# Three layer norms spread over the last output chunk before them and the first units after them

**Trace summary.** The page is one execution under the profiler, slowest core; times in us unless marked ns, Lnnn a source line. Parts: engine busy times, 40 slices in busy tenths (PEclk is TensorE's granted clock), DMA queues, the critical chain, the costliest instruction groups (busy, mean ns, idle before and its releaser), DMA issues.

```text
span 1589.2 us, 30206 instructions
## 1 busy us (share of the span) xinstructions
PE 1412.3 (89%) x11795; PEld 1290.7 (81%) x11795; DVE 648.8 (41%) x1249; ACT 429.5 (27%) x772; POOL 578.3 (36%) x328
## 2 busy tenths in 40 slices
PE   6999999999779899987777866868999999999588
PEld 6999999999669778964555554857999999999578
DVE  5212222232452146857899131564211221423554
ACT  2222222111222333356544410123222222111231
POOL 6334344443344222312463020445433434433352
PEclk9999999999879999999999967987999999999879
DMA  5499657664504322431399459341655657663111
GB/s 213 120 266 324 222 187 244 228 226 154 178 23 154 122 66 78 154 108 54 109 290 272 144 186 329 137 162 44 216 204 186 220 192 256 230 224 126 50 47 43
DMA packets 102934, 269.71 MB, mean 170 GB/s; under 512 B 44497, under 2 KB 44882, under 8 KB 102328
## 3 DMA queue, kind: packets, MB, share of 16 engines
q1 hardware_dynamic: 98216, 257.44, 48.3%
q0 software_dynamic: 3584, 8.39, 1.8%
q10 hardware_dynamic: 1040, 2.62, 1.1%
HBM read 259.78 MB, written 109.10 MB: 232 GB/s over the span
## 4 chain that ended last, share of the span: by engine, by line
PE 76%; DVE 8%; DMA 5%; SPq 4%; issue 2%; ACT 2%; POOL 1%; DVEq 0%; ACTq 0%; POOLq 0%
PE bank L1318 22%; PE bank L1322 21%; PE bank L1320 21%; DMA cache_a_ring<-in_cache_a 4%; DVE idx_scores L1199 2%; DVE x_new L948 2%; PE bank L1400 1%; PE bank L1456 1%; PE bank L1568 1%; PE bank L1558 1%; PE bank L1737 1%; POOL x_rest L536 1%; PE bank L1580 1%; DMA w_raw<-in_w_w_in 1%; SPq L413 1%
## 5 line engine op out<-in xcount | busy, mean ns | idle before, releaser
L526 POOL TENSOR_TENSOR w_rest<-w_raw,w_high 128x1024 fp32r<-128x1024 f32 (+2 forms) x162 | 423.4, 2614 | 740.3 <-ACT w_high L647 740.3
L1318 PE MATMUL bank<-x_high,w_high 128*128 128x272 f32 x1952 | 422.8, 298 | 49.1 <-POOL x_rest L536 46.9
L1322 PE MATMUL bank<-x_high,w_rest 128*128 128x272 f32 x1952 | 409.9, 292 | 0.0
L1320 PE MATMUL bank<-x_rest,w_high 128*128 128x272 f32 x1952 | 409.1, 292 | 0.0
L647 ACT ACTIVATE w_high<-w_raw 128x1024 fp32r<-128x1024 f32 (+2 forms) x162 | 183.7, 1135 | 821.2 <-PE bank L1322 755.6
L1318 PEld LDWEIGHTS bank<-x_high,w_high 128*128 128x128 f32 x1952 | 310.9, 192 | 76.7 <-issue 58.3
L1320 PEld LDWEIGHTS bank<-x_rest,w_high 128*128 128x128 f32 x1952 | 313.5, 193 | 0.0
L1322 PEld LDWEIGHTS bank<-x_high,w_rest 128*128 128x128 f32 x1952 | 311.0, 193 | 0.0
L888 DVE SCALAR_TENSOR_TENSOR hidden<-silu_gate,bank 128x272 f32<-128x272 f32 x88 | 34.6, 435 | 398.0 <-ACT silu_gate L665 398.0
L1322 PE MATMUL bank<-hidden_high,w_rest 128*128 128x272 f32 x704 | 145.7, 288 | 0.0
L1318 PE MATMUL bank<-hidden_high,w_high 128*128 128x272 f32 x704 | 145.5, 288 | 0.0
(11 more groups left out here) (251 smaller groups left out, 1484.5 us busy)
## 6 DMA issues: line engine op xcount, KB each, us to landing
out_a_sample<-in_cache_a SPq DMA_DIRECT2D x73, 1344.0 KB
w_raw<-in_w_wi SPq DMA_DIRECT2D x88, 512.0 KB, 4.9
cache_a_ring<-in_cache_a SPq DMA_DIRECT2D x112, 384.0 KB, 5.0
w_raw<-in_w_wo SPq DMA_DIRECT2D x32, 704.0 KB, 5.6
w_raw<-in_w_w_in SPq DMA_DIRECT2D x26, 512.0 KB, 3.5
w_raw<-in_w_gate SPq DMA_DIRECT2D x8, 640.0 KB, 4.0
idx_pages_ring<-in_cache_b SPq DMA_DIRECT2D x128, 32.0 KB, 1.8
bias_toeplitz<-rev_bias POOLq DMA_DIRECT2D x32, 128.0 KB, 2.7
```

The lines of the kernel that those rows point to most:

```text
L526: nc.gpsimd.tensor_tensor(WL[:, s, 0:tiles, :], RAW[:, slot, 0:tiles, :], WH[:, s, 0:tiles, :].bitcast(F32), ALU.subtract).then_inc(S["lo_ ...
L1318: mm(banks[n][:, 0:HALF], wh, xh[n], start=start, stop=False)
L1320: mm(banks[n][:, 0:HALF], wh, xl[n], start=False, stop=False)
L1322: last = mm(banks[n][:, 0:HALF], wl, xh[n], start=False, stop=stop)
```

**Old kernel.**

| what | value |
|---|---|
| time, median of 3 runs | 1591.25 us (1590.79 to 1596.38) |
| profiled execution, its time | 1590.83 us |
| its span | 1589.2 us |
| TensorE matmul busy | 1412.3 us (89%) |
| TensorE weight load busy | 1290.7 us (81%) |
| VectorE busy | 648.8 us (41%) |
| GpSimd busy | 578.3 us (36%) |
| ScalarE busy | 429.5 us (27%) |
| TensorE on the chain that ended last | 76% of the span |

**Task.**

```python
def layer_norm(x, g, b):
    xf = x.astype(jnp.float32)
    mu = xf.mean(-1, keepdims=True)
    var = jnp.square(xf - mu).mean(-1, keepdims=True)
    return ((xf - mu) * lax.rsqrt(var + LN_EPS) * g + b).astype(x.dtype)

def swiglu(x, wi, wo):
    gate, up = jnp.split(x @ wi, 2, axis=-1)
    return (jax.nn.silu(gate) * up) @ wo

def pre_mix(x, g, b, wi, wo):
    return layer_norm(ALPHA * x + 0.5 * swiglu(x, wi, wo), g, b)   # then h @ w_in
...
def post_mix(h, o_a, o_b, w_out, g1, b1, g2, b2, wi2, wo2, p, ple_proj, ple_gate):
    ...
    h = layer_norm(ALPHA * h + o, g1, b1)
    h = layer_norm(ALPHA * h + 0.5 * swiglu(h, wi2, wo2), g2, b2)
    return h + (p @ ple_proj) * jax.nn.sigmoid(h @ ple_gate)
```

**Change tried.** In the two MLP output stages and in the w_out stage, GpSimd forms the residual high + rest ahead of the chunk, and VectorE adds it to the chunk as the bank is emptied. The sum over chunks 0 to 5 alone gives a provisional mean (scaled by 8/6), which TensorE makes while the seventh chunk is computed; all chunks are centred on it, squared, and the squares of chunks 0 to 6 gathered (on GpSimd, in the middle norm on TensorE). The last chunk is computed for token half 0 and then for half 1, and so are the first two units of the next stage. When a half of the last chunk is there, TensorE sums squares and the two remaining chunks, with the 272 tokens of the half laid out as 4 groups of 32 partitions by 68 columns; the variance, root and reciprocal are taken on 128x68, and one matmul with a masked copy spreads the result to 128x272 in PSUM. Each chunk half is recentred, scaled, given its affine (ScalarE, then a second ScalarE operation for the high part) and split, 6 chunks of 8 on GpSimd and 2 on VectorE. The old layer_norm functions and the running sum go. The core of the diff:

```diff
+PART = 6
+REST_ON_DVE = (3, 7)
+REST_ON_POOL = (0, 1, 2, 4, 5, 6)
...
+        def rest_done(which, h, k):
+            if k in REST_ON_DVE:
+                return S["x_ready_d"], 4 * which + 2 * h + REST_ON_DVE.index(k) + 1
+            return S["x_ready"], KD + 12 * which + 6 * h + REST_ON_POOL.index(k) + 1
...
+            def residual(which, m):
+                if m == 0 and which != 1:
+                    pool.wait_ge(S["hl_done"], KF * (which // 2 + 1))
+                if m == 4 and which == 2:
+                    pool.wait_ge(S["p_split"], 1)
+                nc.gpsimd.tensor_tensor(Y[:, m, :], XH[:, m, :].bitcast(F32), XL[:, m, :].bitcast(F32), ALU.add
+                                        ).then_inc(S["pre_done"], 1)
...
+            def down_rests(which):
+                u0, nxt = FIRST[("wo1", "", "wo2")[which]], FIRST[("w_in", "", "gate")[which]]
+                for t in range(15):
+                    rest_of(u0 + t)
+                    if 2 <= t < 2 + KD:
+                        residual(which, t - 2)
+                add_square(which, 1)
+                add_square(which, 2)
+                rest_of(u0 + 15)
+                for m in range(3, 7):
+                    add_square(which, m)
+                rest_of(nxt)
+                x_rests(which, 0)
+                rest_of(nxt + 1)
+                x_rests(which, 1)
+                for t in (2, 3):
+                    rest_of(nxt + t)
...
+            def affine(which, h, k):
+                n = 2 * KD * which + KD * h + k + 1
                     act.wait_ge(S["ln_in"], 48)
...
...
+                nc.scalar.activation(half(Y, k, h), half(Y, k, h), ACT.Identity, bias=b, scale=g
+                                     ).then_inc(S["xn_done"], 1)
+                act.wait_ge(S["xn_done"], n)
+                nc.scalar.activation(half(XH, k, h), half(Y, k, h), ACT.Copy).then_inc(S["xh_ln"], 1)
+            def down_stage(which):
...
+                else:
+                    for t in range(2, 15):
+                        high_of(u0 + t)
+                    for m in range(4):
+                        square(which, m)
+                    high_of(u0 + 15)
+                    for m in range(4, 7):
+                        square(which, m)
+                    square_last(which, 0)
+                    deviation(which, 0)
+                    high_of(nxt)
+                    for k in range(4):
+                        affine(which, 0, k)
+                    square_last(which, 1)
+                    high_of(nxt + 1)
+                    for k in range(4, 6):
+                        affine(which, 0, k)
+                    deviation(which, 1)
+                    for k in range(6, KD):
+                        affine(which, 0, k)
+                for k in range(KD):
+                    affine(which, 1, k)
...
+            def evacuate(which, m):
+                u0, per = FIRST[("wo1", "w_out", "wo2")[which]], (2, 1, 2)[which]
+                dve.wait_ge(S["unit_used"], u0 + per * (m + 1))
+                for n in range(2):
+                    last = v.scalar_tensor_tensor(half(Y, m, n), half(Y, m, n), ALPHA, BANK[2 * (m % 2) + n][:, 0:HALF],
+                                                  ALU.mult, ALU.add)
+                return last
+            def part_sum(which):
+                for m in range(PART):
+                    dve.wait_ge(S["pre_done"], KD * which + m + 1)
+                    evacuate(which, m).then_inc(S["y_part"], 1)
+                    dve.wait_ge(S["y_part"], PART * which + m + 1)
+                    for n, (a, b) in enumerate(HALVES):
+                        acc = BANK[6 + n][:, 0:HALF]
+                        if m == 1:
+                            last = v.tensor_tensor(acc, half(Y, 0, n), half(Y, 1, n), ALU.add)
+                        elif m > 1:
+                            last = v.tensor_tensor(SUM[:, a:b] if m == PART - 1 else acc, acc, half(Y, m, n), ALU.add)
+                    if m == PART - 1:
+                        last.then_inc(S["sum_done"], 1)
+                    elif m:
+                        own.done(last)
+            def centre(which):
+                dve.wait_ge(S["mean_ps"], which + 1)
+                dve.wait_ge(S["pre_done"], KD * which + KD)
+                for m in (6, 7):
+                    for n in range(2):
+                        last = v.scalar_tensor_tensor(half(Y, m, n), BANK[4 + n][:, 0:HALF], -PART_SCALE / ALPHA,
+                                                      half(Y, m, n), ALU.mult, ALU.add)
+                own.done(last)
+                for m in range(PART):
+                    for n in range(2):
+                        last = v.scalar_tensor_tensor(half(Y, m, n), BANK[4 + n][:, 0:HALF], -PART_SCALE,
+                                                      half(Y, m, n), ALU.mult, ALU.add)
+                    last.then_inc(S["centred"], 1)
+                evacuate(which, 6).then_inc(S["centred"], 1)
...
+            def variance(which, h):
+                dve.wait_ge(S["stat_ps"], 2 * which + h + 1)
+                bank = BANK[6 + h]
+                mean, power = bank[:, HALF + QUARTER:HALF + 2 * QUARTER], bank[:, HALF:HALF + QUARTER]
+                own.done(v.tensor_copy(STAT[:, h, :], mean))
+                own.done(v.tensor_tensor(STAT[:, h, :], STAT[:, h, :], STAT[:, h, :], ALU.mult))
+                v.scalar_tensor_tensor(STAT[:, h, :], power, LN_EPS, STAT[:, h, :], ALU.add, ALU.subtract
+                                       ).then_inc(S["var_sb"], 1)
+            def inverse(which, h):
+                dve.wait_ge(S["std_sb"], 2 * which + h + 1)
+                own.done(v.reciprocal(STAT[:, h, :], STAT[:, h, :]))
+                a, b = HALVES[h]
+                v.tensor_tensor(SPREAD[which][:, a:b].rearrange("p (g t) -> p g t", g=4), spread(STAT[:, h, :], 1, 4),
+                                spread(GROUP_MASK, 2, QUARTER), ALU.mult).then_inc(S["rsm_done"], 1)
+            def recentre(which, h, k):
+                v.tensor_tensor(half(Y, k, h), half(Y, k, h), BANK[4 + h][:, 0:HALF], ALU.subtract
+                                ).then_inc(S["recentred"], 1)
+            def scale(which, h, k):
+                if k == 0:
+                    dve.wait_ge(S["r_ps"], 2 * which + h + 1)
+                dve.wait_ge(S["recentred"], 2 * KD * which + KD * h + k + 1)
+                v.tensor_tensor(half(Y, k, h), half(Y, k, h), BANK[6 + h][:, 0:HALF], ALU.mult).then_inc(S["zed"], 1)
...
+                part_sum(which)
+                centre(which)
+                evacuate_last(which, 0)
+                variance(which, 0)
+                for k in range(3):
+                    recentre(which, 0, k)
+                inverse(which, 0)
...
+                else:
+                    recentre(which, 0, 3)
+                    for k in range(4):
+                        scale(which, 0, k)
+                        recentre(which, 0, k + 4)
+                    evacuate_last(which, 1)
+                    scale(which, 0, 4)
+                    x_rest(which, 0, 3)
+                    scale(which, 0, 5)
+                    variance(which, 1)
+                    scale(which, 0, 6)
+                    scale(which, 0, 7)
+                    inverse(which, 1)
...
+            def tile_half(bank, s, j, xh, xl, start, stop):
+                wh, wl = WH[:, s, j, :], WL[:, s, j, :]
+                mm(bank[:, 0:HALF], wh, xh, start=start, stop=False)
+                mm(bank[:, 0:HALF], wh, xl, start=False, stop=False)
+                return mm(bank[:, 0:HALF], wl, xh, start=False, stop=stop)
+            def part_mean(which):
+                if which == 0:
+                    pe.wait_ge(S["ones_done"], 1)
+                pe.wait_ge(S["sum_done"], which + 1)
+                for n, (a, b) in enumerate(HALVES):
+                    last = mm(BANK[4 + n][:, 0:HALF], ONES[:], SUM[:, a:b], start=True, stop=True)
+                last.then_inc(S["mean_ps"], 1)
+            def stats(which, h):
+                def quarters(out_at, values, start, stop):
+                    for g in range(4):
+                        a = HALF * h + QUARTER * g
+                        last = mm(BANK[6 + h][32 * g:32 * g + 32, out_at:out_at + QUARTER], ONES[:, 0:32],
+                                  values[:, a:a + QUARTER], start=start, stop=stop, skip_group_check=True)
+                    return last
+                if which == 1:
+                    pe.wait_ge(S["squared"], 7 * which + 7)
+                    for m in range(7):
+                        quarters(HALF, square_slot(which, m), m == 0, False)
+                else:
+                    pe.wait_ge(S["sq_added"], 6 * (which // 2 + 1))
+                    quarters(HALF, SUM[:], True, False)
+                pe.wait_ge(S["centred"], 7 * which + 7)
+                pe.wait_ge(S["y_last"], 2 * which + h + 1)
+                for m in (6, 7):
```

(169 more changed lines are left out.)

159 lines of the change are left out of this document (110 added, 49 removed).

**Forecast.** TensorE was taken to bound the kernel on both sides of each norm; removing 25 + 18 + 25 = 68 us, less 5 us for remaining low clock, gave 1591 - 63 = 1528 us, between 1504 and 1558.

**After the run.** Run time went down by 3.5%.

The changed kernel takes 1535.09 us (median of 4 runs, 1532.84 to 1542.24) against 1591.02 us before, a ratio of 0.9652 with a 95% interval of 0.961 to 0.9694. Its profiled execution took 1532.94 us, with a span of 1531.3 us.

The account below looks back on a forecast made before the run.

Parts of the forecast that it names:

- a norm costs 38.7 us: First norm: 50.7 us of stretch minus 12.0 us of other matmuls, part idle, part matmuls at low granted clock.
- all three are alike: The three norms stall alike, each of two waits standing three times; together they cost about 116 us.
- the sums and squares would go under chunks six and seven: Last chunk's sum, mean, centring and most squares leave the path and run under chunks six and seven.
- half 0's statistics under the last chunk's second half: At each norm, half 0's statistics run under half 1 of the last chunk; no separate size given.
- 14 had been estimated: First and last norms: 14 us left at each, extra matmuls included, so 25 us removed at each.
- the middle norm: Middle norm: 21 us left, 18 us removed, for fewer tiles to hide under and more small matmuls.
- 5 us of low clock: All norms: some low clock remains after the shorter stalls, put at 5 us in all.
- few matmuls of the last chunk to hide under: Middle norm: its last chunk has 8 tiles instead of 22 to hide under, one reason for 21 us left.
- 40 small matmuls for the statistics of each half: Middle norm: statistics take 40 small matmuls per half, the other reason for 21 us left.
- The pace of the rests: Chain per half: rests of 0.85 us; six rests and a weight split make GpSimd some 8 us, so units wait.

**Why the forecast held, and where it missed.**

**The outcome and its main cause.** The kernel went from 1591.02 to 1535.09 us because the norms' statistics now run under matmuls, above all because the mean is formed before the last chunk. Prices are read from three norm stretches, each from the emptying of the sixth chunk before a norm to the third unit or hidden chunk behind it (for the last norm, to the end), in one profiled execution of each kernel. Issuing the mean only after the last chunk, with all else kept that doesn't need it, brought the time back to 1597.21 us: 60.5 us in the three stretches, where the whole change had saved 58.8. TensorE's idle time there, 72.8 us before and 26.2 after, was 75.4 us again. Of these, 26.5 us are two waits, one at each outer norm, for GpSimd's six additions of squares, where the kernel before has three; the change hides them under matmuls. So the 60.5 us are the price of the early mean in this arrangement, and what it brings with another way of gathering the squares stays open. The token halves are worth 22.7 us, but only behind an early mean (2.0 us without it), since without the mean half 0 has no statistics to take while half 1 is computed. The layout of the statistics in 128x68 is worth 9.7 us: with 128x272 instead, the kernel took 1546.79 us.

**What was right.** The forecast was 1528 us, between 1504 and 1558, faster with a chance of 0.94. It argued that a norm costs 38.7 us, idle time and slow matmuls together, that all three are alike, that the sums and squares would go under chunks six and seven and half 0's statistics under the last chunk's second half. The stretches bear this out: at the steady pace of 16.5 us for an MLP output chunk and 6.0 us for a unit, the first stretch is worth 33.1 + 18.0 = 51.1 us of its 90.1, which leaves 39.0 for the norm, and 15.6 after the change; 14 had been estimated. At the pace of 6.0 us for an attention output chunk and 12.0 for a hidden chunk, the middle stretch is worth 12.0 + 36.1 = 48.1 us of its 87.4, which leaves 39.3.

**The term that was mis-sized: the middle norm.** It was to save 18 us and saved 13.3, so that about 26 us are left there and not 21 (23.4 and 22.1 us were saved at the outer norms, against 25 each; 5 us of low clock had been allowed for all three together, so 63 were forecast in the stretches and 58.8 came). The forecast had two reasons why the middle norm would keep more: few matmuls of the last chunk to hide under, and 40 small matmuls for the statistics of each half. The first fits: computing both halves together costs only 3.0 us there, against 10.6 and 9.1 at the outer norms. The second is a part: 28 of the 40, which sum the squares, took 1.04 us for one half and 1.82 us for the other at the lower clock, the other twelve 0.44 and 0.30 us. What the sum had no term for is an operation of VectorE that is stretched. The middle norm costs some 10 us more than the first. About half of that is busy time: those small matmuls, and more matmuls at the lower clock (0.91 granted in the stretch, against 0.95). The other half is waits: TensorE was idle for 74.1 - 64.7 = 9.4 us in the middle stretch, against 4.7 in the first, and 3.9 of them were for the masked copy of the reciprocal, whose result is spread to all partitions. On VectorE that copy took 2.39 us, and 0.44 us for the other half. Timeline of the changed kernel at that place:

```profile
1032.19 2.34 POOL L546 TENSOR_TENSOR w_rest<-w_raw,w_high 128x1024 fp32r<-128x1024 f32 x1 [12.11 <-ACT w_high L709]
...
1032.43 2.39 DVE L1079 TENSOR_TENSOR rstd_mid<-stat,consts_sb 128x272 f32<-128x272 f32 x1
...
1034.88 1.26 PE L1603 MATMUL bank<-rstd_mid,ones 128*128 128x272 f32 x2 [3.88 <-DVE rstd_mid L1079]
...
1041.77 0.44 DVE L1079 TENSOR_TENSOR rstd_mid<-stat,consts_sb 128x272 f32<-128x272 f32 x1
```

GpSimd's weight split had started 0.24 us earlier, and the copy, which reads two operands in SBUF, ended only after it. The change had moved this weight split, which ran under the last chunk before, to just where the chain runs. The changed kernel and the three with the halves, the early mean or both undone make this copy 24 times: the 10 copies that start with a weight split under way take 2.39 to 3.15 us, the other 14 take 0.44. An estimate from these lines is that 1.95 of the 3.9 us of wait are the stretch, and the rest the chain itself. At all three norms a rest on VectorE is stretched in the same way (2.46, 2.44 and 2.99 us against 0.44), and TensorE waits 5.1 us for these three. What the kernel would gain with the splits elsewhere is not shown, as no run moved them alone.

**The pace of the rests was put to the wrong engine.** A rest is the subtraction that forms the low part of a chunk half of x. The forecast had GpSimd set the pace, with rests of 0.85 us, some 8 us for a half with a weight split. In the trace a rest takes 0.77 us, and GpSimd stands idle before ten of the twelve rests of the first norm (0.16 to 2.43 us), waiting for ScalarE, which needs 0.97 us for each chunk half: its affine step takes 0.60 us and not the 0.42 that halving the 0.84 us for 544 columns gave. It hardly changed the sum, as 8 x 0.97 = 7.8 us for a half.

**In this arrangement, cheaper steps alone bring nothing.** With both overlaps undone, the early mean and the token halves, and the cheap steps kept (the 0.57 us reciprocal for a half where it was 3.55 for the whole, sums held in PSUM, residuals made ahead) the kernel took 1602.37 us. In that order GpSimd's additions of squares, which the overlap hides, keep TensorE waiting 13.2 us at each outer norm. No run put the cheap steps into the old order one at a time.

**What to carry to other kernels.**

Where a reduction over all chunks stands between two matrix products, form its first term from the chunks that are done and correct it later: once the bulk of the work is centred, squared and summed under running matmuls, only what depends on the last chunk is on the path, and splitting that chunk by tokens gives even this something to hide under. Test such a change by undoing its parts one at a time and together: here computing the last chunk by token halves was worth 22.7 us or 2.0 us, depending on whether the mean was early. In what is left on the path, the next thing to try is to place a co-running engine's long operations away from the few short ones that the bottleneck waits for; no run here did.

**What the runs showed of the hardware.**

- VectorE's operations on two SBUF operands stretched when a GpSimd weight split was under way: the masked copy of the reciprocal took 2.39 us against 0.44, ending 0.29 us after the 2.34 us weight split beside it; a rest on VectorE in the first norm took 2.46 us against 0.44, beside a split from 432.34 to 434.70. In four kernels, 10 of 24 such copies started 0.03 to 0.25 us after a split and took 2.39 to 3.15 us; the other 14 took 0.44. In the changed kernel, VectorE's operations of the same size with one operand in PSUM took 0.42 to 0.44 us throughout. The Trainium skill, page "SBUF — State Buffer", section "SBUF: two separate sides", describes an exclusive lock between a VectorE operation with two SBUF inputs and a GpSimd operation that reads SBUF, which whichever starts first holds for the whole instruction; the trace agrees, with these numbers.
- Four matmuls that each fill 32 output partitions run nearly side by side: seven chunks of 272 columns were summed in 1.04 us as 28 matmuls of 68 columns and in 3.48 us as 7 of 272 in the kernel with 128x272 statistics, 3.3 times as long, both at a granted clock of 1.00. The Trainium skill, page "TensorE: Matmul & The Clock Gate", section "Part 3: Packing small matmuls — row/col tiling", says that the 32 PSUM partitions at which an output starts choose its column tile in the array, and that matmuls in different tiles run concurrently; the trace agrees, with the 3.3.
- What stands between the norms took 561 to 571 us in kernels that differ only at the norms. A price of 10 us would have been lost in whole times, and was read from stretches cut at the same events.
